# Attention in a two-layer decoder trunk: key and value projection groups placed in other blocks of a head

## The diff under test

Each head still has 12 groups, in the same order; they are given to other blocks. Before, blocks 0 to 7 of a head take 2, 2, 2, 1, 1, 1, 2, 1 groups; after, 1, 1, 1, 2, 2, 2, 2, 1. In the last head, before, 2, 2, 2, 1, 1, 0, 0, 0; after, 1, 1, 1, 2, 2, 1, 0, 0. The release of a head's value slab moves from block 4 to block 5, because the last group now falls there.

```diff
-        FILL_A = [(4,), (6,), (8,), (10,), (11,), (12,), (13,), (15,)]
-        FILL_B = [(5,), (7,), (9,), (), (), (), (14,), ()]
+        FILL_A = [(4,), (5,), (6,), (7,), (9,), (11,), (13,), (15,)]
+        FILL_B = [(), (), (), (8,), (10,), (12,), (14,), ()]
...
-                if n == 4:
+                if n == 5:
                     retire(kv_full, 12 * (h + 1))
```

## What the kernel has to compute

```python
def shared_kv(h, kv_norm, w_kv):
    k, v = jnp.split(rmsnorm(h, kv_norm) @ w_kv, 2, axis=-1)
    ...

def diff_attn_prompt(q, k, v, lam, rel_bias):        # 1024 tokens, blocks of 128 queries, 4 heads
    def block(args):
        q_blk, start = args
        s = jnp.einsum('bqhcd,bkhcd->bhcqk', q_blk, k).astype(jnp.float32) * scale
        s = s + rel_bias_for(rel_bias, q_pos, k_pos)[None, :, None]
        a = diff_combine(s, lam, k_pos[None, :] <= q_pos[:, None])   # softmax 1 - lam * softmax 2
        return jnp.einsum('bhqk,bkhv->bqhv', a.astype(v.dtype), v)
    ...
```

## Where the time went without the edit

| what | value |
|---|---|
| time, median of 3 | 2938.0 us (2936.41 to 2946.57) |
| profiled execution: time, span | 2941.9 us, 2940.2 us |
| TensorE busy over the span | 2793.2 us (95%) |
| VectorE, ScalarE, GpSimd busy | 42%, 20%, 37% |
| TensorE busy in 1625 to 1680 us | 49.95 of 55 us, granted clock 0.97 |
| TensorE busy in 1790 to 1850 us | 57.00 of 60 us, granted clock 1.00 |
| TensorE busy in 1900 to 1950 us | 44.75 of 50 us, granted clock 0.97 |

### One profiled run, no edit

How to read it: one execution, slowest core, us unless ns; L and a number is a source line. 1 busy time by engine, 2 the same in 40 slices (tenths; PEclk the granted TensorE clock), 3 DMA queues, 4 the chain that set the end, 5 groups by cost and what they waited for, 6 DMA issues and landing times.

```text
span 2940.2 us, 43377 instructions
## 1 busy us (share of the span) xinstructions
PE 2793.2 (95%) x17613; PEld 2701.5 (92%) x17613; DVE 1241.0 (42%) x2142; ACT 578.2 (20%) x1152; POOL 1079.1 (37%) x938
## 2 busy tenths in 40 slices
PE   4999999989999999999999999985999999999998
PEld 3999999979999999999999788764799999999998
DVE  6245544443533333333351444565543333333335
ACT  4122222221300000000020233344030000000003
POOL 4333333314443344334437312320443443344331
PEclk7999999989999999999999999997999999999999
DMA  3111111121111111111131111145221111111111
GB/s 101 37 45 52 52 52 52 59 98 41 44 44 58 44 44 43 58 44 43 44 110 49 59 34 49 50 140 197 102 58 44 44 44 58 43 44 44 58 44 58
DMA packets 202239, 175.04 MB, mean 60 GB/s; under 512 B 6290, under 2 KB 185093, under 8 KB 202062
## 3 DMA queue, kind: packets, MB, share of 16 engines
q1 hardware_dynamic: 161728, 138.49, 15.2%
q10 hardware_dynamic: 40334, 33.95, 3.6%
HBM read 147.06 MB, written 25.36 MB: 59 GB/s over the span
## 4 chain that ended last, share of the span: by engine, by line
PE 87%; DVE 7%; ACT 2%; issue 1%; POOL 1%; DMA 1%; ACTq 0%; SPq 0%; PEld 0%; DVEq 0%; POOLq 0%; PEldq 0%
PE ps L704 25%; PE ps L706 25%; PE ps L705 25%; PE ps L899 3%; PE ps L1123 2%; PE ps L1143 1%; DVE rstd L1835 1%; DVE stats L2108 1%; DVE k_page L2173 1%; ACT probs L1608 1%; DVE probs L2102 1%; DVE act_lo L1840 1%; DVE act_whole L1792 1%; PE ps L1226 0%; PE ps L932 0%
## 5 line engine op out<-in xcount | busy, mean ns | idle before, releaser
L704 PE MATMUL ps<-act_hi,w_hi 128*128 128x344 f32 (+2 forms) x3808 | 1246.2, 327 | 32.8 <-DVE act_lo L1818 14.9
L705 PE MATMUL ps<-act_lo,w_hi 128*128 128x344 f32 (+2 forms) x3808 | 1223.4, 321 | 0.0
L706 PE MATMUL ps<-act_hi,w_lo 128*128 128x344 f32 (+2 forms) x3808 | 1223.0, 321 | 0.0
L663 POOL TENSOR_TENSOR w_hi<-w_stage,ones 128x512 fp32r<-128x512 f32 (+1 forms) x412 | 429.3, 1073 | 1395.6 <-PEq L754 1332.0
L704 PEld LDWEIGHTS ps<-act_hi,w_hi 128*128 128x128 f32 x3808 | 721.5, 189 | 50.0 <-issue 35.6
L705 PEld LDWEIGHTS ps<-act_lo,w_hi 128*128 128x128 f32 x3808 | 721.3, 189 | 3.9 <-issue 2.2
L706 PEld LDWEIGHTS ps<-act_hi,w_lo 128*128 128x128 f32 x3808 | 721.2, 189 | 0.0
L667 POOL TENSOR_TENSOR w_lo<-w_stage,w_hi 128x512 fp32r<-128x512 f32 (+1 forms) x412 | 539.6, 1341 | 8.1
L2022 DVE TENSOR_TENSOR resid<-resid,ps 128x344 f32<-128x344 f32 x528 | 269.8, 512 | 189.1 <-PE ps L706 188.7
L704 PE MATMUL ps<-h_hi,w_hi 128*128 128x344 f32 x1056 | 339.2, 321 | 2.5 <-DVE resid L2022 2.5
L705 PE MATMUL ps<-h_lo,w_hi 128*128 128x344 f32 x1056 | 337.2, 319 | 0.0
(11 more groups left out here) (277 smaller groups left out, 2220.3 us busy)
## 6 DMA issues: line engine op xcount, KB each, us to landing
w_stage<-in_w_gate_up SPq DMA_DIRECT2D x88, 512.0 KB, 5.0
w_stage<-in_w_down SPq DMA_DIRECT2D x44, 512.0 KB, 4.2
w_stage<-in_w_in_a SPq DMA_DIRECT2D x32, 512.0 KB, 5.2
w_stage<-in_w_kv SPq DMA_DIRECT2D x16, 512.0 KB, 4.4
k_page<-in_cache_k SPq DMA_DIRECT2D x16, 512.0 KB, 4.2
v_page<-in_cache_v SPq DMA_DIRECT2D x16, 512.0 KB, 5.9
w_stage<-in_w_out_b SPq DMA_DIRECT2D x12, 512.0 KB, 4.8
x_spill<-resid ACTq DMA_DIRECT2D x8, 516.0 KB, 2.8
```

The source lines that it names most:

```text
L663: last = g.tensor_tensor(hi[:, part], WST[:, part], ones[:, 0:1].to_broadcast([P, quarter]), ALU.mult)
L704: pe.matmul(out, wh, xh, start=first, stop=False)
L705: pe.matmul(out, wh, xl, start=False, stop=False)
L706: return pe.matmul(out, wl, xh, start=False, stop=last)
```

## Expected

TensorE bounds the attention stage, busy for nearly all of it. Covered waits and two clock drops gain about 21 us, new waits cost 10, leaving 11, with 1 dropped for the tail: 2928 us, 8 in 10 between 2918 and 2940.

## Measured

New time over old: 0.9972, so close to no change.

| | before | after |
|---|---|---|
| median of 20 runs each | 2943.6 us | 2933.8 us |
| ratio of times, 95% interval | 1 | 0.9972 (0.9965 to 0.9978) |
| profiled execution: time, span | 2941.9, 2940.2 us | 2935.55, 2933.8 us |
| attention stage, head 0 | 91.3 us | 89.2 us |
| head 1 | 96.8 us | 93.3 us |

A forecast was written before the change was run, and what follows sets the result against it.

The forecast's parts named there:

- the waits ahead of the scores: TensorE's waits for ScalarE's weights copy: 5.9 us removed in head 0, some 3.5 in each of heads 1 and 2.
- That a group behind the turning hides ScalarE's copy: Blocks 3, 4 and 5: a second projection group after the turning covers head 0's waits of 2.04, 2.41 and 1.42 us.
- The length of a group, given as 4.2 us: One projection group on TensorE lasts about 4.2 us (1680.76 to 1684.97), more than each wait it should cover.
- New waits of 2.5 us a head in blocks 0 to 2: Blocks 0 to 2 lose their second group; estimated cost 2.5 us a head, 10 us for four heads.
- Two clock drops of 1.7 us gained: Score matmuls of 4.94 us against 3.67 read as a granted-clock drop; two drops of 1.7 us counted as removed.
- That the later release of the slabs is just early enough: Weight slabs are released one block later, taken to be just early enough for GpSimd's split.
- the rival that put 4 us in three heads on it: Next head's first value group waits some 4 us; with small-block waits of 5 us a head, near 2949 us; no separate chance.
- The last head: 5 us off: Last head, whose end had no groups before: about 5 us of waits for ScalarE's copy removed.

## Review

### Why the prediction was right in its size and wrong in some of its parts

The forecast was 10 us faster than 2938 and within 0.5%; measured were 8.2 us, ratio 0.9972. (Over 20 runs the kernel before took 2943.6 us and not 2938.) The parts, one by one.

**The main cause.** One of the three moved groups brings the gain, as far as the times can tell: with the group from block 0 moved to block 4 alone the kernel took 0.9971 of the time before, and with the other two alone 0.9998. Block 0's group delayed ScalarE: ScalarE idled 3.57 us for that group's turned keys, with the row factor of the head (two table loads) in its queue behind them, and TensorE then waited 1.83 us in block 1. With the row factor put ahead of that copy and no group moved, that wait vanished and the kernel took 0.9985 of the time, about half of the gain. In heads 1 and 2 the one moved group opens a wait of 1.19 us behind block 0 and closes two: the 1.25 us behind block 4, and 1.35 of the 1.83 us in block 1. A head falls from about 95.1 us to 93.4, about 1.4 us of it in waits that the trace names. The prediction had nothing of this wait in its sum: it counted only the waits ahead of the scores.

**That a group behind the turning hides ScalarE's copy: right.** The waits behind blocks 3, 4 and 5, 5.87 us in head 0 and 3.5 in each of heads 1 and 2, are all gone after the change. The place is what counts: with the same counts of groups by block but the second one ahead of the turning, the kernel took 1.0034 of the time before. The length of a group, given as 4.2 us, leaves out its first matmul, which began at 1680.05; with it the group took 4.92 us there, part of it at the lower clock, which changes nothing in the argument.

**New waits of 2.5 us a head in blocks 0 to 2: too small.** They measured 3.85 us in head 0 and 3.03 in the others (1.19, 0.87, 0.97), 12.9 in all where 10 were in the sum. With this price the groups from blocks 1 and 2 do not pay: moved alone, in heads 1 and 2 they open 1.84 us and close 2.28, and 0.96 comes back in block 5 ahead of the turned rows.

**Two clock drops of 1.7 us gained: this step failed.** The sum counted them as removed. With only the last head changed, heads 0 and 1 had the same waits (2.42 us) and no drop, 3.25 us of scores in place of 4.94; and with one group moved a drop appeared in head 0 in spite of it. The drops differ between executions, so the traces of before and after differ by 11.0 us in the stage, of which 3.4 are this luck. In two executions without a drop, the one with only the last head changed and the one with the whole change, heads 0 to 2 took 89.6, 95.1 and 95.1 us against 89.2, 93.3 and 93.3: 4.0 us in all. Whether shorter waits make drops rarer stays open: none in the nine heads 0 to 2 of the three kernels with all groups moved there (after, heads 0 to 2 alone, second group ahead), but six in the fifteen of the five kernels that kept some or all of the old places there, one trace each.

**That the later release of the slabs is just early enough: missed by 1.3 us.** In head 0 the first value group of head 1 waited 1.30 us for GpSimd's split, whose last part had begun at 1697.78 and taken 4.96. It was not the value slab's release in block 5, the one that the diff shows, that came too late. The key slab's release hangs on group 10, which went from block 3 to block 4; GpSimd began the next key slab's split 45.9 us into the stage in place of 34.7, and the value slab's load, scaling and split followed from there. Heads 1 and 2 had no such wait; the rival that put 4 us in three heads on it did not come.

**The last head: 5 us off, 2.5 on; open.** The waits for ScalarE's copy that were to go fell by 4.65 us: 0.96 and 1.02 went, and 3.91 became 1.24. From its block 1's scores to its block 7's scores the head was 5.6 us shorter after the change (80.5 to 74.9 us), and 2.1 came back in the rest, where line 1133's matmuls waited 4.69 us for VectorE in place of 0.50. VectorE took 11.8 us in place of 9.7 from the weights of block 6 to the logits of block 7, for the same operations: two multiplications of 128x1024 took 4.27 us in place of 3.42, two small copies 0.96 in place of 0.26 and two small products 1.06 in place of 0.29, all while GpSimd was splitting a weight slab (until 1987.5 us). That GpSimd slowed them is an inference from the overlap; no run separates it. The granted clock differs too: TensorE was busy 90.9 us in this head before and 84.7 after, with the same matmuls. With the last head alone changed its trace was 2.4 us shorter, but the time was 0.9999 (0.9990 to 1.0009), which neither shows nor excludes that much.

The errors cancelled in part: 3.4 us of clock that were no gain, 2.9 of new waits too few and 1.3 for the slab, 7.6 in all, against some 1.35 us in each of three heads, 4.1 in all, that had not been seen. For heads 0 to 2 the sum had 5.4 us without the clock (5.9 and twice 3.5, less 7.5), and the traces without a drop show 4.0. The other 4 or so of the 8.2 us can lie in the last head, in rarer drops or in the spread between executions, and no run says in which. That the forecast came so near is in part luck.

### What to carry to other kernels

A filler covers a wait only where it stands between the producer's last instruction and the consumer's first; the same filler a few instructions earlier in the block covered nothing here and cost about 0.6% against the right place (1.0034 against 0.9972 of the time before). Before work is moved off an engine's stretch, look at what stands in the other engines' queues behind the small instructions that follow that work: here a copy for which ScalarE idled 3.57 us held up two table loads, and moving those ahead of it gained 0.15% (0.05 to 0.24 by the interval). A stretch at a lower clock in one trace belongs in a sum only if a second execution of the same code shows it.

### What the runs showed of the hardware

TensorE's clock fell in the middle of work, not at once after a wait: 1.00 from 1675.80 to 1677.00 us, 0.54 from 1677.00 to 1679.00, after a wait of 2.41 us and 2.04 us ten microseconds earlier; in another execution the same waits left it at 1.00. The levels are 1.2 and 2.4 GHz. By the Trainium skill, "TensorE: Matmul & The Clock Gate", section "What's actually happening", the number of matmuls that run at the lower clock at the start of a kernel varies between runs of the same kernel. The two traces show such a difference in the middle of one, 4.94 against 3.25 us for the same score matmuls.

A table load of ScalarE took 1.28 us each time, and the second followed the first after 1.53 us (1730.40 to 1731.93), the small function between them included. The Trainium skill, "ScalarE: Activation LUTs", section "What ACT_TABLE_LOAD costs", gives 1.283 us for the load, which agrees, and about 2.66 us for every switch to a different set, a drain included. Here the second load began 1.53 us after the first with a function between them, so the load with its function took less than that figure, and the measurement decides.

The same VectorE operation took longer in some places where GpSimd worked beside it: two multiplications of 128x1024 in the last head took 2.35 us at 1975.76 in the kernel before, with GpSimd idle, 3.42 at 1988.18 with GpSimd's split beside them for the first 1.2 us, and 4.27 at 1979.65 after the change with a split beside them throughout.
